# Sum-of-squares norms by Sqrt and reciprocal, RoPE rotations after the turned differences, and the first mixing products in one block

## The edit

Three things are changed. (1) In the attention loop of the first stack, the rotation of chunk u + 3 moves from ahead of the scores of unit u + 2 to behind the turning of the difference of unit u. (2) In the second block, the products for the first two output chunks of the DeltaNet projection, which were issued operand chunk by operand chunk around the turning of the last attention output, are taken out, and the loop behind makes all eight chunks once the whole operand is ready. (3) The factors (x + eps)^-0.5 of the four RMS norms and the two LayerNorms of the first stack, made on ScalarE as Ln and then Exp, become a Sqrt on ScalarE and a reciprocal of 528 values per partition on VectorE.

```diff
--- before.py
+++ after.py
@@ -997,12 +997,12 @@
                 conv_mean_rows()
                 f = 0
                 for u in range(UNITS1):
-                    if 1 <= u <= 4:
-                        rotated(u + 3)
                     if u + 2 < UNITS1:
                         scores(u + 2)
                     differences_turned(u)
-                    if u == 6:
+                    if 1 <= u <= 4:
+                        rotated(u + 3)
+                    elif u == 6:
                         conv_square_rows()
                     elif u >= 11:
                         out_fill(f)
@@ -1548,23 +1548,12 @@
                 key_blocks_out(u, "win", p_win[u % 2], vw, REP * HD, first_key(units[u][1]) // P)
                 compressed_out(u)
                 gate_fill(u, range(3, KD))
-
-            def first_mixed(chunks):
-                for k in chunks:
-                    pe.wait_ge(o_ready, k + 1)
-                    for n in range(2):
-                        last = product(ps[:, n, :], PN_MDN % 2, k, n, odn_hi[:, k, :], odn_lo[:, k, :], k == 0, k == KD - 1)
-                        if k == KD - 1:
-                            last.then_inc(products_done, 1)
-
-            pe.wait_ge(w_split, N0 + PN_MDN + 3)
-            first_mixed(range(0, 4))
             turned_out(UNITS - 1)
-            first_mixed(range(4, KD))
+
             pe.wait_ge(gate_copied, UNITS)
             pe.wait_ge(p_t_ready, len(turn_no))
             for m, (pn, hi, lo) in enumerate(((PN_MDN, odn_hi, odn_lo), (PN_MNS, nq_hi, nq_lo))):
-                for c in range(0 if m else 2, KD):
+                for c in range(KD):
                     if c % 2 == 0:
                         pe.wait_ge(w_split, N0 + pn + c // 2 + 3)
                     if c == 0:
@@ -1713,9 +1702,7 @@
 
             def norm(idx):
                 act.wait_ge(sums_done, idx + 1)
-                nc.scalar.activation(rstd_rows, ln_rows_at, ACT.Ln, bias=eps5, scale=1.0 / D).then_inc(rms_ready, 1)
-                act.drain()
-                nc.scalar.activation(rstd_rows, rstd_rows, ACT.Exp, scale=-0.5).then_inc(rstd_ready, 1)
+                nc.scalar.activation(rstd_rows, ln_rows_at, ACT.Sqrt, bias=eps5, scale=1.0 / D).then_inc(rms_ready, 1)
 
             upper(0, 0, None)
             for c in range(KD):
@@ -1852,9 +1839,7 @@
                         nc.scalar.activation(mean_sb, ln_rows_at, ACT.Copy, scale=1.0 / 512).then_inc(ln_mean_copied, 1)
                     if u == 6:
                         act.wait_ge(ln_stat, l + 1)
-                        nc.scalar.activation(ln_rows_at, ln_rows_at, ACT.Ln, bias=eps5, scale=1.0 / 512)
-                        act.drain()
-                        nc.scalar.activation(ln_rows_at, ln_rows_at, ACT.Exp, scale=-0.5).then_inc(ln_rms, 1)
+                        nc.scalar.activation(mean_sb, ln_rows_at, ACT.Sqrt, bias=eps5, scale=1.0 / 512).then_inc(ln_rms, 1)
                     if u == 8:
                         for c in range(4):
                             act.wait_ge(ln_t, l * 4 + (c + 1))
@@ -2274,6 +2259,10 @@
                     if c == KD - 1:
                         last.then_inc(sq_dve, 1)
 
+            def inverse_rows(idx):
+                dve.wait_ge(rms_ready, idx + 1)
+                nc.vector.reciprocal(rstd_rows, rstd_rows).then_inc(rstd_ready, 1)
+                dve.drain()
 
             def by_rows(out, x, half):
                 return nc.vector.tensor_tensor(out, x, rstd_rows[:, HALF * half:HALF * (half + 1)], ALU.mult)
@@ -2328,6 +2317,7 @@
                 nc.vector.tensor_scalar(sub_gain, lay[:, VEC["sub"]:VEC["sub"] + 1], weight[:, 0:1], None, ALU.mult)
                 nc.vector.memset(z[:, :, 0:TAPS - 1], 0.0)
                 dve.drain()
+                inverse_rows(l * 2)
 
                 def add_taps(c, steps):
 
@@ -2357,7 +2347,6 @@
                                                            ALU.mult, ALU.add)
 
                 def scaled_gate(p, j):
-                    dve.wait_ge(rstd_ready, l * 2 + 1)
                     dve.wait_ge(products_done, ev + (EV_GLU + 8 * p + j + 1))
                     by_rows(glu_gate[:, j, :], ps[:, j, 0:HALF], j % 2).then_inc(gate_scaled, 1)
 
@@ -2474,6 +2463,8 @@
                         rope(u + 3)
                     if u == 7:
                         dve.wait_ge(ln_rms, l + 1)
+                        nc.vector.reciprocal(ln_rows_at, mean_sb)
+                        dve.drain()
                     if u in (7, 8):
                         for c in range(2 * (u - 7), 2 * (u - 6)):
                             x = conv[:, c * T1:(c + 1) * T1]
@@ -2511,12 +2502,12 @@
                         if c:
                             add_square(l * 16 + 8, c - 1, ln_rows_at)
                 add_square(l * 16 + 8, KD - 1, ln_rows_at)
+                inverse_rows(l * 2 + 1)
                 glu_at, ff_at = 8, 0
                 for part, n in enumerate(FC):
                     with dve.Fori(0, n // 2) as i:
                         e = ev + EV_FF[part] + i * 8
                         for j in range(4):
-                            dve.wait_ge(rstd_ready, l * 2 + 2)
                             dve.wait_ge(products_done, e + (j + 1))
                             by_rows(glu_gate[:, j, :], ps[:, j, 0:HALF], j % 2).then_inc(gate_scaled, 1)
                         for j in range(4):
```

## What the kernel has to compute

```python
# first block, each of 2 layers, D = 1024, 512 tokens + 16 meta tokens
y = x * rsqrt(mean(x**2) + 1e-5) * norm1_g      # RMS norm, again before the feed-forward (norm2_g)
c = (conv - mean(conv)) * rsqrt(var(conv) + 1e-5)   # LayerNorm of the convolution branch, 512 channels
q, k = rope(q), rope(k)                         # rotation of the halves of each 64-wide head
o = (softmax(q1 k1) - lam * softmax(q2 k2)) @ v # differential attention, causal, 4 heads
x = x + silu(y @ w_gate) * (y @ w_up) @ w_down
# second block
mix = sigmoid(gate_dn) * (o_dn @ w_proj_dn) + sigmoid(gate_nsa) * (o_ns @ w_proj_nsa)
x = x + mix @ w_out
```

## Where the time went without the edit

| | before |
|---|---|
| median of 3 runs | 2738.6 us (2736.33 to 2744.84) |
| profiled execution | 2736.33 us, span 2734.5 us |
| TensorE matmul (PE) busy | 2590.8 us, 95% |
| TensorE weight load busy | 2315.0 us, 85% |
| VectorE busy | 1150.0 us, 42% |
| ScalarE busy | 980.2 us, 36% |
| GpSimd busy | 1323.5 us, 48% |
| chain that ended last | PE 80%, POOL 5%, issue 4%, DVE 3%, ACT 2% |
| PE waiting for the copied difference (L968) | 20.5 us in 20 waits |
| PE waiting for the difference (L949) | 14.4 us in 13 waits |
| PE waiting for a weight panel's low part (L739) | 24.7 us in 10 waits, longest 10.6 |
| VectorE waiting for the LayerNorm factor (L2480) | 6.4 us in 2 waits |

### Its profile

The page is one execution under the profiler, slowest core; times in us unless marked ns, Lnnn a source line. Parts: engine busy times, 40 slices in busy tenths (PEclk is TensorE's granted clock), DMA queues, the critical chain, the costliest instruction groups (busy, mean ns, idle before and its releaser), DMA issues.

```text
span 2734.5 us, 47648 instructions
## 1 busy us (share of the span) xinstructions
PE 2590.8 (95%) x18759; PEld 2315.0 (85%) x18759; DVE 1150.0 (42%) x2015; ACT 980.2 (36%) x1744; POOL 1323.5 (48%) x790
## 2 busy tenths in 40 slices
PE   8988999999997999999899898999999989999999
PEld 7957999999994999999878688788777767788887
DVE  6874421125687432122667544202566613320210
ACT  4344422223435332222456321433555542321221
POOL 4762765568574466566744310223111155564562
PEclk9999999999998999999899899999999999999999
DMA  5210222322220122232313000312111142232322
GB/s 159 78 47 17 92 80 79 104 81 89 94 64 30 34 91 84 94 98 69 100 58 112 17 2 17 93 62 64 53 47 47 47 162 78 76 108 93 92 92 77
DMA packets 175678, 203.93 MB, mean 75 GB/s; under 512 B 6436, under 2 KB 160647, under 8 KB 175255
## 3 DMA queue, kind: packets, MB, share of 16 engines
q1 hardware_dynamic: 172176, 199.57, 22.6%
q10 hardware_dynamic: 3334, 2.06, 0.3%
HBM read 193.23 MB, written 8.39 MB: 74 GB/s over the span
## 4 chain that ended last, share of the span: by engine, by line
PE 80%; POOL 5%; issue 4%; DVE 3%; ACT 2%; POOLq 2%; DVEq 1%; DMA 1%; SPq 0%; ACTq 0%
PE ps L739 17%; PE ps L740 17%; PE ps L741 17%; PE ps L1620 7%; POOL wlo L2941 4%; PE ps L990 3%; PE ps L1489 3%; POOLq L2986 2%; PE ps L1471 1%; PE ps L1434 1%; POOL conv L2984 1%; PE ps L1213 1%; PE ps L1459 1%; PE ps L1247 1%; PE ps L1450 1%
## 5 line engine op out<-in xcount | busy, mean ns | idle before, releaser
L2941 POOL TENSOR_TENSOR wlo<-wraw,whi 128x1024 fp32r<-128x1024 f32 x364 | 875.4, 2426 | 894.3 <-ACT whi L1704 894.1
L739 PE MATMUL ps<-hn_hi,whi 128*128 128x264 f32 (+1 forms) x2752 | 889.1, 323 | 22.1 <-POOL wlo L2941 9.7
L740 PE MATMUL ps<-hn_lo,whi 128*128 128x264 f32 (+1 forms) x2752 | 876.9, 319 | 0.0
L741 PE MATMUL ps<-hn_hi,wlo 128*128 128x264 f32 (+1 forms) x2752 | 875.5, 318 | 0.0
L739 PEld LDWEIGHTS ps<-hn_hi,whi 128*128 128x128 f32 x2752 | 521.6, 190 | 60.3 <-issue 18.8
L741 PEld LDWEIGHTS ps<-hn_hi,wlo 128*128 128x128 f32 x2752 | 520.9, 189 | 35.6
L740 PEld LDWEIGHTS ps<-hn_lo,whi 128*128 128x128 f32 x2752 | 521.9, 190 | 31.6
L1704 ACT CAST whi<-wraw 128x2048 fp32r<-128x2048 f32 x182 | 346.6, 1904 | 556.1 <-PE ps L741 380.9
L739 PE MATMUL ps<-ff_hi,whi 128*128 128x264 f32 x704 | 201.0, 285 | 4.1 <-POOL wlo L2941 4.1
L741 PE MATMUL ps<-ff_hi,wlo 128*128 128x264 f32 x704 | 200.3, 285 | 0.0
L740 PE MATMUL ps<-ff_lo,whi 128*128 128x264 f32 x704 | 199.9, 284 | 0.0
(11 more groups left out here) (489 smaller groups left out, 4301.3 us busy)
## 6 DMA issues: line engine op xcount, KB each, us to landing
wraw<-in_w_in SPq DMA_DIRECT2D x54, 1024.0 KB, 5.3
wraw<-in_w_gate_up SPq DMA_DIRECT2D x44, 1024.0 KB, 5.1
wraw<-in_w_up SPq DMA_DIRECT2D x16, 1024.0 KB, 5.4
wraw<-in_w_down SPq DMA_DIRECT2D x16, 1024.0 KB, 5.0
wraw<-in_w_out SPq DMA_DIRECT2D x12, 1024.0 KB, 5.1
wraw<-in_w_down SPq DMA_DIRECT2D x16, 768.0 KB, 4.4
wraw<-in_w_down SPq DMA_DIRECT2D x16, 640.0 KB, 4.0
gate_dram<-gate_out SPq DMA_DIRECT2D x16, 256.0 KB, 2.1
```

What stands on the lines that cost most here:

```text
L739: nc.tensor.matmul(dst, whi[:, slot, c:c + P], rhs_hi, start=start, stop=False)
L740: nc.tensor.matmul(dst, whi[:, slot, c:c + P], rhs_lo, start=False, stop=False)
L741: return nc.tensor.matmul(dst, wlo[:, slot, c:c + P], rhs_hi, start=False, stop=stop)
L2941: last = nc.gpsimd.tensor_tensor(wlo[:, slot, part], wraw[:, slot, part], whi[:, slot, part].bitcast(F32), ALU.subtract)
```

## Measured

The kernel now needs 0.85% more time.

The changed kernel took 2763.18 us (median of 6 runs, 2756.41 to 2767.41) against 2739.47 us of the kernel before (median of 6). The ratio is 1.0085, 95% interval 1.0066 to 1.0104: 0.85% slower. The profiled execution took 2760.11 us; its span is 2758.3 us, 23.8 us over the 2734.5 us of before.

The account below looks back on a forecast made before the run. VectorE was taken to set the pace around units 1 to 4 of the first stack's attention. Terms 12.8 + 3.6 + 1.0 - 2.8 gave about 14 us slower, less a little slack: 2751 us, 8 in 10 between 2741 and 2762.

Parts of the forecast that it names:

- the round trip: First stack's attention, units 1 to 4: VectorE waits for turning (0.69 us) and rotation (1.16 us), up to 1.8 us per unit.
- The rotation: Rotation behind the turned difference, first stack's attention: 1.6 us for each of four units in two layers, 12.8 us slower.
- The LayerNorms: First stack's LayerNorm: VectorE already waits for the factor; the reciprocal detour adds about 1.8 us per layer, 3.6 us slower.
- The RMS norms: Four RMS norms: reciprocal replaces a table load and an Exp, mostly hidden by product work; 1 us slower for all four.
- The early products taken out: Second block's projection: the third panel's wait absorbs some 5.6 us of shifted work; sparing the half-speed stretch gives about 2.8 us faster.
- The other side: Rotation fills PE's wait for the copied difference, earlier scores let VectorE run on, reciprocal hidden, clock's gain remains: 2734 us.
- The slack: Slack elsewhere in the kernel was to take up a little of the sum of about 14 us.

## Looking back

### Why the prediction had the direction and the round trip right and the cost of the rotation too small

The prediction was 2751 us (2741 to 2762), slower, and the kernel took 2763.2 us, 1 us over the range and 24 us over the kernel before where 12 us more had been forecast.

**The main cause** is the rotation moved behind the turned difference. With that move alone the kernel took 2765.5 us against 2743.67 (ratio 1.0094, 1.0073 to 1.0115), as much as the whole change (1.0085, 1.0066 to 1.0104). VectorE finishes a RoPE chunk directly behind the difference of each of units 1 to 4. Before, the rotation it needs was ready by the time VectorE had finished that difference. Behind the turning, the rotation cannot start before the difference is done, so four times per layer the work goes to TensorE and back while VectorE, until then busy 4.68 of 5 us, stands still. The stretch from the turning of unit 1 to that of unit 6 grew from 20.0 and 19.7 us in the two layers to 30.1 and 30.3 us, 20.7 us in all. The rotation put only behind the scores, one place earlier, left it at 20.6 and 20.4 us and the time at a ratio of 1.0013 (0.9999 to 1.0027).

Point by point:

- **The rotation, predicted 12.8 us: right in kind, the term mis-sized.** Measured in the trace it is 20.7 us. The prediction priced each of eight round trips at 1.6 us, from the turning (0.69 us) and the rotation (1.16 us) as they ran before. What it left out is TensorE's clock. The new waits left TensorE idle about 3 us in each round, the granted clock between 184 and 194 us was 0.77 and 0.66 where it had been 1.00, and the first three rotations took 1.97 us. With added matmuls in the idle time the clock there was 1.00, the rotation took 1.06 us, VectorE's wait in the third round was 1.64 us and not 2.97, and the stretch from unit 1 to unit 6 took 25.7 us. So the round trips with the clock held at 1.00 cost at most 11.7 us, close to the 12.8 forecast, and the half clock at least another 9.0, which was in no term of the sum. The step that failed is the price of the round trip: it was taken from one fast rotation, although the next one in the same trace of the kernel before, 5 us later, took 1.97 us in windows with a granted clock of 0.54 and 0.77, where VectorE did not wait for it. The same prediction counted that clock effect as a gain in another stage. The Trainium skill, "TensorE: Matmul & The Clock Gate", Part 1, says that the throttled state is the default and that activity releases it. The trace agrees: 0.66 and 0.77 with the new waits, 1.00 once matmuls filled them.
- **The LayerNorms, predicted 3.6 us: right, measured 2.9 us.** The reciprocal of 528 values took 3.46 us (3.7 from the slope of the small ones). With the norms alone changed, the first VectorE multiply behind it came 1.8 us later, as forecast, and the stretch from the turning of unit 6 to that of unit 8 grew by 1.4 us a layer; in the whole change it grew by 1.5 and 1.4 us.
- **The RMS norms, predicted 1 us in all: no cost in the trace.** A Sqrt, fewer table loads (two for the four norms, eight before) and a 3.45 us reciprocal stand in for Ln and Exp, and the work around them covers what that costs: from the weight copy behind the 16th product of the output projection in layer 1 to the transposed factors of layer 2, a stretch that holds two of these norms, it is 463.3 us in both kernels. With the norms alone changed, the kernel took 4 us more by the medians and 0.15 to 0.45% (4 to 12 us) by the ratio; above the 2.8 us of the LayerNorms the cause is not settled.
- **The early products taken out, predicted 2.8 us faster: right, measured 2.4 us.** TensorE waits 5.7 us for the low parts of the operand and 2.2 us for the third weight panel, instead of 10.6 us for that panel. The panel lets TensorE go on equally late in both kernels (37.6 and 37.9 us into the stage). The gain is the one forecast, by the clock: the half-speed stretch no longer follows the wait for the panel, and the products behind it took 22.1 us and not 24.8. Alone, this part left the time as it was, ratio 1.0001 (0.9988 to 1.0014), and its stage 2.5 us shorter.
- **The other side**, that the rotation fills TensorE's wait for the copied difference, did happen: that wait fell from 20.5 to 14.5 us. It is worth nothing, as VectorE's chain was what set the pace, and the wait for the difference grew by 18.3 us.
- **The slack, forecast as about 2 us to take off: nothing shows it.** The terms add up to 14.6 us and the forecast was put at 12.4 over the 2738.6 us of the kernel before, without a row for the difference. Outside the stretches named here the profiled execution became 2.6 us longer, 1.5 of them in the dense stretch behind unit 11, and not shorter.
- **The range was too narrow.** The changed kernel's six runs lie between 2756.41 and 2767.41 us, and the dense stretch behind unit 11 took 48.5 us in one layer and 53.1 or 54.6 us in the other, within one profile of either kernel and with the same instructions, by how long the granted clock dipped. That alone is 5 to 6 us, half of the room that the range left above the forecast.

### What to carry to other kernels

Where two engines hand work to each other once per step, look up what each instruction waits for before it is moved: an instruction that the pacing engine needs next must not stand in the same queue behind one that waits for that engine's current result. One place makes the difference; here it was the place ahead of the turning or behind it, at 0.1% or 0.9% of the time. And price an added wait of TensorE with the matmul times at half clock, as the clock can be down behind the wait. One row of the kernel before is not enough for such a price: here the row used had a rotation of 1.16 us, and the next rotation in the same trace took 1.97 us. Read all instances, with the granted clock beside each.

### What the runs showed of the hardware that was not expected

The same pair of rotation matmuls (128x264 each) took 1.05 to 1.16 us at a granted clock of 1.00 and 1.97 us in stretches that showed 0.50 to 0.84, in the kernel before as in the changed one. Keeping TensorE busy with useless matmuls, with the rotation still behind the turning, shortened the attention loop by 4.5 us a layer. The times do not show the gain: 2761.05 us, 0.76% (0.52 to 1.01) over the kernel before, against 0.94% (0.73 to 1.15) with the rotation moved and no matmuls added. The profiled execution of the one was 9.5 us shorter than that of the other. A gain of 9 us in 2760 needs more runs than these to be seen in the whole.
